# Gate and up of two step pairs per dense network by Strassen's seven block products

**Profile.** How to read it: one execution, slowest core, us unless ns; L and a number is a source line. 1 busy time by engine, 2 the same in 40 slices (tenths; PEclk the granted TensorE clock), 3 DMA queues, 4 the chain that set the end, 5 groups by cost and what they waited for, 6 DMA issues and landing times.

```text
span 2242.8 us, 27250 instructions
## 1 busy us (share of the span) xinstructions
PE 2107.7 (94%) x11052; PEld 1296.3 (58%) x11052; DVE 1013.9 (45%) x1645; ACT 744.6 (33%) x1207; POOL 28.4 (1%) x38
## 2 busy tenths in 40 slices
PE   4989999998999999989877999999999999989998
PEld 3348743333333333333324888778888888867887
DVE  6975612222222212222215554775545545685545
ACT  6045321111111111111104444565445444375443
POOL 0000000000000000000000000100000000200000
PEclk9999889999999999999998999999999999999999
DMA  7773799999999999999997544435444543413441
GB/s 322 285 296 131 273 416 413 413 429 426 428 426 428 427 428 426 429 427 427 426 428 312 206 188 149 150 115 208 184 169 184 210 170 141 165 58 148 190 188 65
DMA packets 43506, 633.84 MB, mean 283 GB/s; under 512 B 5104, under 2 KB 5104, under 8 KB 6288
## 3 DMA queue, kind: packets, MB, share of 16 engines
q1 hardware_dynamic: 43376, 632.04, 68.6%
HBM read 630.97 MB, written 1.05 MB: 282 GB/s over the span
## 4 chain that ended last, share of the span: by engine, by line
PE 75%; DMA 16%; DVE 4%; ACT 4%; issue 1%; SPq 0%; DVEq 0%; ACTq 0%
DMA piece<-in_moe 15%; PE bank L2397 13%; PE bank L2274 13%; PE bank L2276 13%; PE bank L2275 13%; PE bank L2438 6%; PE bank L2372 3%; PE bank L2462 2%; PE bank L1027 2%; PE bank L2749 1%; PE bank L2785 1%; PE bank L340 1%; PE bank L714 1%; PE bank L2413 1%; DVE prob_n L1270 1%
## 5 line engine op out<-in xcount | busy, mean ns | idle before, releaser
L2397 PE MATMUL bank<-piece,xeT 128*64 128x512 f32 (+1 forms) x2304 | 449.3, 621 | 53.8 <-DMA piece<-in_moe 45.7
L2280 DVE TENSOR_TENSOR ffn_lo<-slot,ffn_hi 128x2048 fp32r<-128x2048 f32 x132 | 302.4, 2291 | 191.5 <-ACT ffn_hi L2906 191.5
L2397 PEld LDWEIGHTS bank<-piece,xeT 128*64 128x64 f32 (+1 forms) x2304 | 135.3, 131 | 334.0 <-issue 311.9
L2906 ACT ACTIVATE ffn_hi<-slot 128x2048 fp32r<-128x2048 f32 x132 | 252.2, 1913 | 125.9 <-PE bank L2276 114.7
L2274 PE MATMUL bank<-ffn_hi,hT_hi 128*128 128x512 f32 x672 | 265.6, 395 | 0.0
L2276 PE MATMUL bank<-ffn_hi,hT_lo 128*128 128x512 f32 x672 | 262.3, 390 | 0.0
L2275 PE MATMUL bank<-ffn_lo,hT_hi 128*128 128x512 f32 x672 | 261.6, 389 | 0.0
L2518 DVE TENSOR_TENSOR hT<-hT,bank 128x512 f32<-128x512 f32 x144 | 92.1, 681 | 254.2 <-PE bank L2462 254.0
L2567 DVE TENSOR_SCALAR work<-bank 128x256 f32<-128x256 f32 x60 | 25.5, 424 | 329.1 <-PE bank L2406 329.1
L2276 PEld LDWEIGHTS bank<-ffn_hi,hT_lo 128*128 128x128 f32 x672 | 126.1, 188 | 27.1
L2275 PEld LDWEIGHTS bank<-ffn_lo,hT_hi 128*128 128x128 f32 x672 | 126.3, 188 | 25.5
(11 more groups left out here) (747 smaller groups left out, 2776.8 us busy)
## 6 DMA issues: line engine op xcount, KB each, us to landing
piece<-in_moe SPq DMA_DIRECT2D x190, 2048.0 KB, 26.5
slot<-in_ffn SPq DMA_DIRECT2D x44, 3072.0 KB, 10.3
slot<-in_ada SPq DMA_DIRECT2D x16, 1024.0 KB, 5.1
slot<-in_nsa_in SPq DMA_DIRECT2D x5, 2048.0 KB, 7.5
slot<-in_merge SPq DMA_DIRECT2D x3, 3072.0 KB, 13.3
slot<-in_ada SPq DMA_DIRECT2D x2, 3072.0 KB, 18.7
slot<-in_w_in SPq DMA_DIRECT2D x6, 1024.0 KB, 8.8
slot<-in_hy_in SPq DMA_DIRECT2D x3, 2048.0 KB, 7.7
```

Source lines behind the costliest of these rows:

```text
L2280: return dve.tensor_tensor(lo, x, hi.bitcast(F32), ALU.subtract)
L2397: mm = pe.matmul(bank[n * c:n * (c + 1), :], x[:, kt, :], w[i][:, at:at + 512], start=kt == 0, stop=False)
L2906: act.activation(k["ffn_hi"][:, ffn_room(m, piece), :], k["ring"][it.slot][:, piece * PIECE:(piece + 1) * PIECE], ACT.Copy).then_inc(s["ff ...
```

**Starting point.**

| what | value |
| --- | --- |
| time, median of 3 runs | 2247.02 us (2246.14 to 2247.46) |
| the profiled execution's own time | 2244.58 us |
| its span in the profile | 2242.8 us |
| granted TensorE clock, mean | 0.981 of full |
| TensorE matmul busy | 2107.7 us (94%) |
| VectorE busy | 1013.9 us (45%) |
| ScalarE busy | 744.6 us (33%) |
| HBM read | 630.97 MB |

**Reference program.**

```python
def swiglu(x, w_gate, w_up, w_down):
    return (jax.nn.silu(x @ w_gate) * (x @ w_up)) @ w_down
...
for layer in range(2):
    h = h + 0.5 * swiglu(rms_norm_2(h, ffn_norm[layer, 0]), ...)
    mixed = mla_gla_mixer(...) if layer % 2 == 0 else nsa_mixer(...)
    h = h + mixed
    h = h + 0.5 * swiglu(rms_norm_2(h, ffn_norm[layer, 1]), ...)
```

**Modification.** Steps 4 and 5, and steps 8 and 9, of each network form a pair. The product of a pair (256 tokens by 1024, times 1024 by 1024) is cut in two along each of its three extents and formed from seven block products, each of 128 rows, a contraction of 512 and 512 columns, that is 4 x 3 = 12 matmuls. Four sums of the token blocks (S1 to S4) are taken once per network and split into high and low parts; four sums of the weight blocks (T1 to T4) are taken by VectorE for each pair, in the slots and in a room behind the ring. The block products are joined by VectorE in six additions from the PSUM banks, after ScalarE has copied two of them out. The down products of a pair run in the order m+1, m, with one half of the next step's gate and up before each. Ring slots are freed in that order too. Some semaphores elsewhere are merged, without a change to the order of work.

```diff
+FFN_PAIRS = (4, 8)
+FFN_DOWNS = (0, 1, 2, 3, 5, 4, 6, 7, 9, 8, 10)
+FFN_POS = {m: p for p, m in enumerate(FFN_DOWNS)}
+FFN_BLOCKS = ("A11 B11", "S4 B22", "A12 B21", "S2 T2", "S1 T1", "S3 T3", "A22 T4")
...
-            item(f"ffn{q}_{m}", ("ffn", q * FFN_STEPS + m), SLOT, (sig["ffn_down_lo"], base + m + 1))
+            item(f"ffn{q}_{m}", ("ffn", q * FFN_STEPS + m), SLOT, (sig["ffn_down_lo"], base + FFN_POS[m] + 1))
...
+def ffn_turns():
+    forms, turns = {}, []
+    def plain(m, piece):
+        forms[m, piece] = len(forms) + 1
+        turns.append((piece, (m, piece)))
+    def pair(m):
+        spare = DOWN_ROOM[m + 1]
+        for n, room in enumerate((spare, 0, 1, spare, 0, 1, spare)):
+            forms[m, FFN_BLOCKS[n]] = len(forms) + 1
+            turns.append((room, (m, FFN_BLOCKS[n])))
+    def down(m):
+        turns.append((DOWN_ROOM[m], m))
+    def both(m):
+        for piece in range(2):
+            plain(m, piece)
+    both(0)
+    for m in range(1, FFN_PAIRS[0]):
+        both(m)
+        down(m - 1)
+    for m in FFN_PAIRS:
+        pair(m)
+        down(m - 1)
+        plain(m + 2, 0)
+        down(m + 1)
+        plain(m + 2, 1)
+        down(m)
+        if m + 3 < FFN_STEPS:
+            both(m + 3)
+            down(m + 2)
+    down(FFN_LAST)
+    return forms, turns
+FFN_FORMS, FFN_TURNS = ffn_turns()
+FORM_ROOM = {what: room for room, what in FFN_TURNS}
+FFN_COUNT = len(FFN_FORMS)
...
+    def block(m, name, bank, fresh):
+        room, form = FORM_ROOM[m, name], first + FFN_FORMS[m, name]
+        pe.wait_ge(s["ffn_w_hi"], form)
+        pe.wait_ge(s["ffn_w_lo"], form)
+        for kk in range(half_kt):
+            w = [k[part][:, room, kk * 512:(kk + 1) * 512] for part in ("ffn_hi", "ffn_lo")]
+            mm = split_product(pe, bank[:, :], block_rows(name.split()[0], kk), w, fresh and kk == 0, kk == half_kt - 1, not fresh)
+        mm.then_inc(s["gu_ready"], 1)
+    def pair(m):
+        a, b, c, d = pair_banks(k, q, m)
+        pe.wait_ge(s["act_ready"], base + m)
+        block(m, "A11 B11", a, True)
+        pe.wait_ge(s["ffn_joined"], 13 * q + 1)
+        block(m, "S4 B22", c, True)
+        turn(m - 1)
+        pe.wait_ge(s["ffn_kept"], kept_count(q, m, 1))
+        block(m, "A12 B21", a, False)
+        block(m, "S2 T2", b, True)
+        pe.wait_ge(s["ffn_kept"], kept_count(q, m, 2))
+        block(m, "S1 T1", c, True)
+        pe.wait_ge(s["ffn_joined"], joined_count(q, m, "U2"))
+        block(m, "S3 T3", b, False)
+        pe.wait_ge(s["act_ready"], base + m + 1)
+        block(m, "A22 T4", d, True)
...
+    for m in FFN_PAIRS:
+        pair(m)
+        down(m - 1)
+        turn(m + 1)
+        gate_up(m + 2, 0)
+        turn(m)
+        down(m + 1)
+        gate_up(m + 2, 1)
         down(m)
...
+    def rows_whole():
+        vs.mark(dve.tensor_tensor(whole, k["hT_hi"][:, :, :].bitcast(F32), k["hT_lo"][:, :, :].bitcast(F32), ALU.add))
+    def rows_sums():
+        a11, a12, a21, a22 = (whole[:, half * 4:half * 4 + 4, t * P:(t + 1) * P] for t in range(TT) for half in range(2))
+        room = {name: sum_room(k, name).rearrange("p (a b) -> p a b", a=4) for name in FFN_SUMS}
+        vs.wait()
+        dve.tensor_tensor(room["S1"], a21, a22, ALU.add).then_inc(s["ffn_sum"], 1)
+        dve.tensor_tensor(room["S3"], a11, a21, ALU.subtract).then_inc(s["ffn_sum"], 1)
+        dve.wait_ge(s["ffn_sum"], 12 * q + 1)
+        dve.tensor_tensor(room["S2"], room["S1"], a11, ALU.subtract).then_inc(s["ffn_sum"], 1)
+        dve.wait_ge(s["ffn_sum"], 12 * q + 3)
+        dve.tensor_tensor(room["S4"], a12, room["S2"], ALU.subtract).then_inc(s["ffn_sum"], 1)
+    def sums_low():
+        for n, name in enumerate(FFN_SUMS):
+            dve.wait_ge(s["ffn_kept"], 8 * q + n + 1)
+            ins = low_part(dve, sum_low(k, name), sum_room(k, name), sum_high(k, name))
+        ins.then_inc(s["ffn_joined"], 1)
+    def pair_sum(m, name):
+        b11, b21, b12, b22 = (ffn_slot(k, q, m + c)[:, r * PIECE:(r + 1) * PIECE] for c in range(2) for r in range(2))
+        t1, t2 = k["behind"][:, 0:PIECE], b11
+        if name == "T1":
+            ins = dve.tensor_tensor(t1, b12, b11, ALU.subtract)
+        elif name == "T3":
+            ins = dve.tensor_tensor(b12, b22, b12, ALU.subtract)
+        elif name == "T2":
+            dve.wait_ge(s["ffn_sum"], sum_count(q, m, "T1"))
+            dve.wait_ge(s["ffn_w_lo"], FFN_COUNT * q + FFN_FORMS[m, "A11 B11"])
+            ins = dve.tensor_tensor(t2, b22, t1, ALU.subtract)
+        else:
+            dve.wait_ge(s["ffn_sum"], sum_count(q, m, "T2"))
+            dve.wait_ge(s["ffn_w_lo"], FFN_COUNT * q + FFN_FORMS[m, "A12 B21"])
+            ins = dve.tensor_tensor(b21, t2, b21, ALU.subtract)
+        ins.then_inc(s["ffn_sum"], 1)
+    def pair_landed(m):
+        for n in (m, m + 1):
+            it = k["plan"][f"ffn{q}_{n}"]
+            dve.wait_ge(k["landed"][it.slot], it.landed)
+    def join(m, name):
+        a, b, c, d = pair_banks(k, q, m)
+        first, fifth = k["behind"][:, 2048:2560], k["behind"][:, 2560:3072]
+        keep = k["gate"]
+        third, fourth = fifth, k["joined"][:, :]
+        form = {"U2": "S2 T2", "C12": "S1 T1", "U3": "S3 T3", "C21": "A22 T4"}
+        if name in form:
+            dve.wait_ge(s["gu_ready"], FFN_COUNT * q + FFN_FORMS[m, form[name]])
+        if name == "U2":
+            dve.wait_ge(s["ffn_kept"], kept_count(q, m, 1))
+            ins = dve.tensor_tensor(keep, first, b, ALU.add)
+        elif name == "W":
+            dve.wait_ge(s["ffn_kept"], kept_count(q, m, 2))
+            dve.wait_ge(s["ffn_joined"], joined_count(q, m, "U2"))
+            ins = dve.tensor_tensor(keep, keep, fifth, ALU.add)
+        elif name == "C12":
+            dve.wait_ge(s["ffn_joined"], joined_count(q, m, "W"))
+            ins = dve.tensor_tensor(keep, keep, c, ALU.add)
+        elif name == "U3":
+            ins = dve.tensor_tensor(third, first, b, ALU.add)
+        elif name == "C22":
+            dve.wait_ge(s["ffn_joined"], joined_count(q, m, "U3"))
+            ins = dve.tensor_tensor(fourth, third, c, ALU.add)
+        else:
+            ins = dve.tensor_tensor(third, third, d, ALU.subtract)
+        ins.then_inc(s["ffn_joined"], 1)
+    def pair(m):
+        low(m, "A11 B11")
+        pair_landed(m)
+        pair_sum(m, "T1")
+        turned_low(m - 2)
+        pair_sum(m, "T3")
+        low(m, "S4 B22")
+        pair_sum(m, "T2")
+        swiglu(m - 1)
+        low(m, "A12 B21")
+        pair_sum(m, "T4")
+        low(m - 1)
+        low(m, "S2 T2")
+        turned_low(m - 1)
+        low(m, "S1 T1")
+        low(m, "S3 T3")
+        join(m, "U2")
+        low(m, "A22 T4")
+        for name in PAIR_JOINS[1:5]:
+            join(m, name)
+        low(m + 2, 0)
+        swiglu(m + 1)
+        join(m, "C21")
+        swiglu(m)
+        low(m + 1)
+        turned_low(m + 1)
+        low(m + 2, 1)
+        low(m)
+        turned_low(m)
...
+def ffn_form_high(k, act, q, what):
+    s = k["sig"]
+    room = FORM_ROOM[what]
+    m = what if isinstance(what, int) else what[0]
+    block = what if isinstance(what, int) else what[1]
+    if isinstance(block, int) or block.split()[1][0] == "B":
+        it = k["plan"][f"ffn{q}_{m + 1 if block == 'S4 B22' else m}"]
+        act.wait_ge(k["landed"][it.slot], it.landed)
+    else:
+        act.wait_ge(s["ffn_sum"], sum_count(q, m, block.split()[1]))
+    free = room_free(s, q, what)
+    if free is not None:
+        act.wait_ge(*free)
+    act.activation(k["ffn_hi"][:, room, :], ffn_plain(k, q, what), ACT.Copy).then_inc(s["ffn_down_hi"] if isinstance(what, int) else s["ffn_w_hi"], 1)
...
+    def sums_high():
+        for n, name in enumerate(FFN_SUMS):
+            act.wait_ge(s["ffn_sum"], 12 * q + n + 1)
+            act.activation(sum_high(k, name), sum_room(k, name), ACT.Copy).then_inc(s["ffn_kept"], 1)
+    def keep(m, n):
+        form, bank = (("A11 B11", 0), ("S4 B22", 2))[n]
+        act.wait_ge(s["gu_ready"], FFN_COUNT * q + FFN_FORMS[m, form])
+        act.activation(k["behind"][:, 2048 + 512 * n:2560 + 512 * n], pair_banks(k, q, m)[bank], ACT.Copy).then_inc(s["ffn_kept"], 1)
+    def pair(m):
+        high(m, "A11 B11")
+        turned_high(m - 2)
+        high(m, "S4 B22")
+        silu(m - 1)
+        high(m, "A12 B21")
+        high(m - 1)
+        keep(m, 0)
+        high(m, "S2 T2")
+        keep(m, 1)
+        turned_high(m - 1)
+        high(m, "S1 T1")
+        high(m, "S3 T3")
+        high(m, "A22 T4")
+        high(m + 2, 0)
+        silu(m + 1)
+        silu(m)
+        high(m + 1)
+        turned_high(m + 1)
+        high(m + 2, 1)
+        high(m)
+        turned_high(m)
```

More of the change, by code:

```diff
@@ new lines, with downs_at, down_ended, room_free @@
+FFN_FORMS, FFN_TURNS = ffn_turns()
+FORM_ROOM = {what: room for room, what in FFN_TURNS}
+FFN_COUNT = len(FFN_FORMS)
+def downs_at(q, p):
+    return 2 + (FFN_STEPS + 3) * q + p
+def down_ended(q, m):
```

(196 more changed lines are left out.)

99 lines of the change are left out of this document (54 added, 45 removed).

**Effect.** Run time stayed within half a per cent, up by 0.45%.

| what | before | after |
| --- | --- | --- |
| time, median of 6 runs each | 2246.71 us | 2256.84 us |
| lowest and highest | 2245.63 to 2247.74 us | 2253.01 to 2259.58 us |
| the profiled execution's own time, its span | 2244.58, 2242.8 us | 2258.86, 2257.0 us |
| granted clock, mean | 0.981 | 0.974 |

The ratio is 1.0045, with a 95% interval of 1.0032 to 1.0058: the kernel became 10.1 us slower. The profiled execution is 2 us above its median, and its span is 14.2 us longer than that of before.

A forecast was written before the change was run, and what follows sets the result against it. TensorE was taken to bound the kernel, busy 179.7 of 180 us. Losses of 28, 4 and 3 us made 35 against 21.7 saved, tempered because the leads were worked out: 2256 us, range 2235 to 2270.

The forecast's parts named there:

- The main wait: Second pair of each network: its first weight sum waits for step 9's late landing, so TensorE waits 3.5 us.
- The saving: Gate and up of a pair: 84 matmuls instead of 96, 2.7 us less, eight pairs, 21.7 us in all.
- The wait before step 6's down product: Start of the second pair: load chain of 30.1 us against TensorE's arrival after about 26.6 us, 3.5 us of wait.
- VectorE's deficit inside the second pair: Down product before the pair to seventh block: VectorE needs 25.2 us, TensorE 22.3 us, a 3 us deficit.
- the first pairs: First pair of each network: its lead hides VectorE's deficit, give or take 1 us; 4 us lost in all.
- the second pairs: Second pair of each network: 3.5 us wait, 3 us deficit and small gaps, 7 us; four networks lose 28.
- the start of the third network's load chain: Where the third network's loads begin: a loss of 3 us.
- The way to the other side: Second pairs: the leads hold, only 2 us a network are lost, kernel takes 2234 us; chance of faster 0.24.

**Why the prediction was right.**

It was forecast that the kernel would take 2256 us, and it took 2256.8. The main wait was named rightly; that the figure is so close is luck, as the terms below show.

**The main cause.** The kernel is 10.1 us slower because the load of step 9 lands too late for the second pair of each network. With the down products of a pair in the order 5, 4, the slot of step 4 is freed last, so step 7 is loaded late (issued 15.2 us ahead of its first matmul, where it had been 29.3); step 6's down parts stand behind step 7's on ScalarE and VectorE; and they free the slot for step 9, whose columns the first weight sum needs, earlier than the kernel before needed them. With only the first quarter of step 7's weights loaded the kernel took 2231.5 us, with a quarter of those of steps 7, 8 and 9 it took 2229.5 us, against 2256.8 us as changed and 2247.2 and 2246.4 us for the kernel before beside them. All of the work on VectorE was still done. These two kernels leave weights out, so they show the time alone.

**The saving.** It was forecast as 12 matmuls for each of eight pairs, 0.226 us each, 21.7 us. With short loads of steps 7, 8 and 9 and without the wait at the end of the second network, the kernel took 2225.3 us, 22.0 us less than the kernel before beside it. In the changed kernel the first pair shows it whole: 2.8 us less in each network.

**The wait before step 6's down product.** The forecast chain was load 10.3, high part 1.9, two low parts 4.6, load 10.3, sum and low part 3.0 us, together 30.1, against 26.6 us until TensorE is there: 3.5 us. In the second network it ran from 1611.9 to 1641.5 us, 29.6 us, and TensorE waited 3.0 us (3.3 at most, 12.3 in four networks). This step held to half a microsecond, 2.8 to 3.3 us in the four networks.

**VectorE's deficit inside the second pair.** It was forecast as 3 us a network, 25.2 us of work against 22.3. Measured were 2.1 us in the second and fourth networks, counted from matmul start to start, and at most 0.7 us in the others, where TensorE had run at half clock for a few matmuls before. As a claim about the amount of work it was too strong: with the short loads of steps 7, 8 and 9 the same work cost TensorE nothing in the second pair. The deficit is only there when VectorE begins the sums without a lead.

**The terms that were off.** 4 us were set down for the first pairs; they lost nothing. 28 us were set down for the second pairs; wait and slow clock together came to 5.3 to 6 us a network, 23 us, instead of 7 each. 3 us were set down for the start of the third network's load chain; at that place, the end of the second network, TensorE waited 4.0 us for the gated rows of step 10, since ScalarE first waited for the landing of the next network's weights, and slow matmuls behind it cost 2.3 us more. With those weight parts taken after the last step instead, the kernel took 2251.5 us, 5.3 us less. Measured, the losses are thus 29 us against 22 saved, where 35 had been counted and then tempered to 31. That makes the kernel 7 us slower; the networks of the profiled execution are 8.1 us longer, and the rest of the measured 10.1 us is of the size by which executions differ. The clock was not in the sum at all: a loss from it of 5.5 us in the networks (1.6 in the first, 2.3 in the second, 1.6 in the third) stood in by chance for the overestimated terms.

**The way to the other side.** It was said that with 2 us lost in each network the kernel would take 2234 us. With short loads of steps 7, 8 and 9 it took 2229.5 us, so the way was there, and what closed it was the landing of these loads, not VectorE's work. Putting step 6's down parts before step 7's, a swap of two lines on two engines, brought the kernel from 2256.8 to 2247.9 us, 5 of these 9 us in the networks; step 9's load was then issued 7.8 us earlier but landed only 1 us earlier, behind the loads of steps 7 and 8. That another order of the down products, and so of the slots, would win the rest with whole loads is not shown; it wasn't run.

**What to carry to other kernels.**

An engine that is idle for 30% of a stretch can still be the one that is waited for: look at what ends its idle time, and follow it back past the first landing to what issued that load. When a reordering makes two ring slots wait for each other (one step's landing holds back the work that frees the slot of another), count the round trip of two loads, not one, against the work that TensorE has in between. Moving a small operation ahead of a late one moves the wait to another matmul; only an earlier landing shortens it. And an earlier issue is not yet an earlier landing: with two other loads under way, 7.8 us at the issue were worth 1 us at the landing. Last, when a change makes one operation take the data of two steps, the second step is needed earlier, and a load that was in time before can be late without having moved.

**What the runs showed of the hardware.**

Nearly equal waits of TensorE were answered by its clock in two ways within one execution. Windows of the changed kernel (length; busy time and count of TensorE matmuls, weight loads, VectorE, ScalarE, GpSimd; granted clock; share and GB/s of the DMA engines): ten microseconds around the wait in the first network, the nine matmuls behind it, what follows them, and then the same wait in the second network. Below them are the first matmuls behind the waits in the second, third and fourth networks.

```profile
1340.00:1350.00 10.00, 7.06 (x24) 5.73 (x25) 10.00 (x7) 4.27 (x4) 0.00 (x0) 0.83 0.01 2
...
1342.90:1346.40 3.50, 3.46 (x9) 2.78 (x10) 3.50 (x2) 1.37 (x1) 0.00 (x0) 0.52 0.00 0
1346.40:1350.00 3.60, 3.60 (x17) 2.95 (x16) 3.60 (x4) 0.00 (x0) 0.00 (x0) 1.00 0.02 5
1641.00:1651.00 10.00, 9.33 (x41) 7.69 (x42) 10.00 (x7) 4.69 (x5) 0.00 (x0) 1.00 0.00 0
```
```profile
1641.67 0.47 PE L2281 MATMUL bank<-ffn_hi,act_hi 128*128 128x512 f32 x1 [3.00 <-DVE act_lo L2287]
1837.37 0.47 PE L2281 MATMUL bank<-ffn_hi,act_hi 128*128 128x512 f32 x1 [2.82 <-DVE act_lo L2287]
2187.35 0.47 PE L2281 MATMUL bank<-ffn_hi,act_hi 128*128 128x512 f32 x1 [3.26 <-DVE act_lo L2287]
```

After an idle time of 3.25 us the granted clock was 0.52 for 3.5 us, which is the level of 1.2 GHz, and the matmuls started 0.43 us apart instead of 0.23; that cost 1.6 us. After 3.00 us in the second network it stayed at 1.00. The fourth network was idle as long as the first (3.26 us) and its matmuls kept their pace of 0.23 us; the third was idle for 2.82 us, and its matmuls then started 0.43 us apart. So the length of the wait alone does not tell. The Trainium skill (TensorE: Matmul & The Clock Gate, "What's actually happening") says that the clock goes between these two levels by how busy TensorE has been, judged over a window that runs free of the kernel. By that the same wait may or may not be caught. This trace agrees in what comes of the four waits; the window itself it does not show.

The slow clock was also not lost in full. In the changed kernel and two of its variants, twelve networks in all, the second wait (2.1 us, for a low part inside the pair) came in the five where the clock had stayed up, and was 0 to 0.7 us in the seven where it had fallen behind the first wait. A slower TensorE gives VectorE a lead. The two variants are the one with step 6's down parts before step 7's and the one with the third network's first parts last.
